# End of a sparse expert layer: rows of 14 experts added to the residual by accumulating indirect reads, rows of the last two by a 0/1 matrix product

**Profiler page.** The page is one execution under the profiler, slowest core; times in us unless marked ns, Lnnn a source line. Parts: engine busy times, 40 slices in busy tenths (PEclk is TensorE's granted clock), DMA queues, the critical chain, the costliest instruction groups (busy, mean ns, idle before and its releaser), DMA issues.

```text
span 847.2 us, 9404 instructions
## 1 busy us (share of the span) xinstructions
PE 766.0 (90%) x3758; PEld 588.1 (69%) x3758; DVE 591.1 (70%) x792; ACT 419.9 (50%) x467; POOL 83.6 (10%) x152
## 2 busy tenths in 40 slices
PE   2999999999999999899999945899999999999930
PEld 2468987889868888787768843677777777777620
DVE  5799999935274492733367364898889988899717
ACT  5544634232274230444262132677787778778601
POOL 5000110110000000000010002127100100000030
PEclk9999999999999999989999966999999999999965
DMA  9505145936947333402030672899999999999144
GB/s 244 203 8 188 36 147 120 139 117 252 341 149 266 132 128 120 176 24 99 1 100 25 257 314 81 303 382 367 339 388 395 404 393 381 398 406 427 71 140 188
DMA packets 45085, 183.21 MB, mean 216 GB/s; under 512 B 8496, under 2 KB 12656, under 8 KB 38576
## 3 DMA queue, kind: packets, MB, share of 16 engines
q1 hardware_dynamic: 36496, 155.46, 50.8%
q0 software_dynamic: 6608, 20.82, 7.5%
q10 hardware_dynamic: 1936, 6.31, 2.0%
HBM read 167.39 MB, written 19.12 MB: 220 GB/s over the span
## 4 chain that ended last, share of the span: by engine, by line
PE 75%; issue 11%; DVE 6%; DMA 5%; ACT 2%; POOL 0%; POOLq 0%; SPq 0%; DVEq 0%
PE bank L1550 71%; PE bank L1553 4%; DMA slot<-in_x_wkv_dram 2%; DMA hreg<-in_x_dram 1%; DMA greg<-z_d,idx_first 1%; DMA kvreg<-y_d,slot_i 1%; DVE slot_r L981 1%; DVE areg L981 1%; DVE areg_r L981 1%; DVE greg L981 0%; DVE hreg L1513 0%; DVE hreg L1512 0%; DVE ureg L981 0%; DVE kvreg L1522 0%; ACT slot_r L680 0%
## 5 line engine op out<-in xcount | busy, mean ns | idle before, releaser
L1550 PE MATMUL bank<-slot_r 128*128 128x512 f32 (+1 forms) x640 | 194.0, 370 | 0.8 <-DVE slot_r L981 0.8
L1550 PE MATMUL bank<-slot_r,greg_r 128*96 128x512 f32 (+1 forms) x416 | 154.0, 395 | 0.0
L1550 PEld LDWEIGHTS bank<-slot_r 128*128 128x128 f32 x640 | 116.1, 188 | 22.1 <-DVE slot_r L981 1.6
L981 DVE TENSOR_TENSOR slot_r<-slot,kvreg_r 128x2048 fp32r<-128x2048 f32 x48 | 109.7, 2287 | 19.4 <-ACT kvreg_r L870 18.9
L981 DVE TENSOR_TENSOR slot_r<-slot,ureg_r 128x2048 fp32r<-128x2048 f32 x48 | 109.5, 2285 | 13.3 <-ACT ureg_r L870 12.8
L870 ACT ACTIVATE kvreg_r<-slot 128x2048 fp32r<-128x2048 f32 x48 | 91.7, 1915 | 17.4 <-PE bank L1550 17.4
L870 ACT ACTIVATE ureg_r<-slot 128x2048 fp32r<-128x2048 f32 x48 | 91.8, 1914 | 16.1 <-PE bank L1550 16.1
L1550 PE MATMUL bank<-kvreg_r,greg_r 128*96 128x512 f32 x256 | 85.3, 405 | 4.2 <-DVE greg_r L981 4.2
L1550 PEld LDWEIGHTS bank<-slot_r,greg_r 128*96 128x96 f32 (+1 forms) x416 | 72.0, 173 | 24.1 <-issue 0.5
L981 DVE TENSOR_TENSOR slot_r<-slot,slot_r 128x2048 fp32r<-128x2048 f32 x34 | 76.2, 2286 | 14.1 <-ACT slot_r L680 13.9
L1550 PE MATMUL bank<-ureg_r,greg_r 128*96 128x512 f32 x256 | 83.1, 395 | 0.0
(11 more groups left out here) (252 smaller groups left out, 1137.0 us busy)
## 6 DMA issues: line engine op xcount, KB each, us to landing
slot<-in_exp_w_dram SPq DMA_DIRECT2D x48, 2048.0 KB, 17.0
slot<-in_w_in_dram SPq DMA_DIRECT2D x6, 2048.0 KB, 9.2
slot<-in_x_wkv_dram SPq DMA_DIRECT2D x4, 2048.0 KB, 9.5
y_d<-greg ACTq DMA_DIRECT2D x16, 384.0 KB, 9.8
gate_d<-greg POOLq DMA_DIRECT2D x16, 256.0 KB, 3.2
greg<-gate_d SPq DMA_DIRECT2D x2, 2048.0 KB, 9.1
slot<-in_w_out_dram SPq DMA_DIRECT2D x2, 2048.0 KB, 10.3
slot<-in_x_wq_dram SPq DMA_DIRECT2D x2, 2048.0 KB, 11.4
```

The costliest lines, as they stand in the source:

```text
L981: return V.tensor_tensor(out=o_, in0=a, in1=b, op=op)
L1550: return nc.tensor.matmul(o_, lhsT=l_, rhs=r_, start=first, stop=last)
```

**Old kernel.**

- median of 3 runs: 850.28 us (848.19 to 852.35)
- the profiled execution, its own time: 848.99 us
- its span in the profile: 847.2 us
- TensorE busy: 766.0 us (90%)
- VectorE busy: 591.1 us (70%)
- ScalarE busy: 419.9 us (50%)
- GpSimd busy: 83.6 us (10%)
- HBM read, written: 167.39 MB, 19.12 MB

**Reference program.**

```python
def hierarchical_moe(zn, ...):             # zn = rms_norm(h, norm_ffn), 512 x 1024
    # comb (512 x 16): weights of the top group's two best experts, else 0
    ...
    out = jnp.zeros_like(z)
    for e in range(N_EXPERTS):             # 16
        hid = jax.nn.silu(z @ w1[e]) * (z @ w3[e])
        out = out + comb[:, e:e + 1] * (hid @ w2[e])
    return out.reshape(b, s, d)

def reference(...):
    ...
    h = h + hierarchical_moe(rms_norm(h, norm_ffn[l]), ...)
    return rms_norm(h, norm_final)
```

**Change tried.** The results of experts 0 to 13 are multiplied with the gate of their slot as ScalarE drains them (`gws`, made by a small product `slot_gates`), and stored in `y_d` as before, which has one more row of zeros. When the last of the 14 is stored, GpSimd issues eight indirect reads with `compute_op=ALU.add` whose target is `h` itself; slots of later experts are turned to the row of zeros (`slot_e`), and the second read of a token tile waits for the first. The results of experts 14 and 15 stay on the chip: they are drained as rounded part and remainder (`turn_hi`, `turn_lo`), and TensorE multiplies them with a 0/1 matrix that puts each slot at its token (`selection`, transposed in iterations 4 and 6, `rows_back`); VectorE adds the sums from PSUM to `h`. `combine` falls away, the reciprocal root is made once for all four token tiles, and the output of the first tile is scaled by ScalarE. The last lower product writes banks 0 and 1. VectorE's first two splits ahead of the loop now wait until the first gather has been issued (`rows_asked`). The branches for overfull experts have their own rows (`yo_d`).

```diff
...
+N_TURN = 2
+N_BACK = NE - N_TURN
...
+        slot_e = sb("slot_e", [P, 2, NT], i32)
+        slot_o = sb("slot_o", [P, 2, NT], i32)
+        gws = sb("gws", [CAP, NE])
...
+        sel, sel_2 = (ar(at_, NT * CAP).rearrange("p (t c) -> p t c", t=NT) for at_ in (3660, 3100))
...
+        selT = [memreg_r[0:CAP, SEQ * i:SEQ * (i + 1)] for i in range(N_TURN)]
...
-        yg1, yg2 = ([r[:, 2048 * a + c * D:2048 * a + (c + 1) * D] for r in (kvreg, greg) for a in range(2)] for c in range(2))
...
-        y_d = nc.dram_tensor("y_d", [SLOTS, D], f32, kind="Internal").ap()
+        y_d = nc.dram_tensor("y_d", [N_BACK * CAP + 1, D], f32, kind="Internal").ap()
...
+        free_early = [chunk_slot(CHUNK_AT[1, N_BACK]), chunk_slot(CHUNK_AT[2, N_BACK - 1])]
+        y_slot = chunk_slot(CHUNK_AT[0, NE - 1])
...
+        yg = [[ring[f][:, D * t:D * (t + 1)] for t in range(NT)] for f in free_early]
+        yt_hi, yt_lo = ([ring_r[y_slot][0:CAP, D * (2 * i + x):D * (2 * i + x + 1)] for i in range(N_TURN)] for x in range(2))
+        y_banks = lambda e: (bank[0], bank[1]) if e == NE - 1 else (bank[4], bank[5])
+        SUM_BANKS = [(2, 3), (4, 5), (6, 7), (0, 1)]
...
+        SEL_AT = {4: 0, 6: 1}
...
             for n, (t, lo, hi) in enumerate(OUT_PARTS):
-                sp.wait_ge(out_ready, n + 1)
-                sp.dma_start(out[0, P * t:P * (t + 1), lo:hi], yg1[t][:, lo:hi]).then_inc(out_stored, 16)
+                if t == 0:
+                    sp.wait_ge(scaled_out, 1)
+                else:
+                    sp.wait_ge(out_ready, n)
+                sp.dma_start(out[0, P * t:P * (t + 1), lo:hi], yg[0][t][:, lo:hi]).then_inc(out_stored, 16)
...
+            pool.dma_start(y_d[N_BACK * CAP:, :].rearrange("o (p r) -> (o p) r", p=P), zeros[:, 0:D // P]).then_inc(zero_stored, 16)
+            pool.dma_start(yo_d[N_OVER * CAP:, :].rearrange("o (p r) -> (o p) r", p=P), zeros[:, 0:D // P]).then_inc(zero_stored, 16)
...
                 gather(e)
+                if e == 0:
+                    pool.sem_inc(rows_asked, 1)
                 if e == 5:
                     list_slots()
             pool.wait_ge(inv_loaded, 16)
+            pool.wait_ge(early_ready, 1)
+            for a in range(2):
+                pool.wait_ge(y_stored[a], 16 * N_BACK // 2)
+            for s in range(2):
+                for t in range(NT):
+                    if s:
+                        pool.wait_ge(back[0][t], 16)
+                    pool.indirect_dma_start(out=h[:, t, :], out_offset=None, in_=y_d,
+                                            in_offset=bass.IndirectOffsetOnAxis(ap=slot_e[:, s, t:t + 1], axis=0),
+                                            compute_op=ALU.add).then_inc(back[s][t], 16)
             pool.wait_ge(tiles_ready, 1)
...
-                pool.nop()
+                pool.wait_ge(all_stored, 1)
+                pool.wait_ge(rows_filled, 32)
+                for t in range(NT):
+                    for s in range(2):
+                        pool.indirect_dma_start(out=yg[s][t], out_offset=None, in_=yo_d,
+                                                in_offset=bass.IndirectOffsetOnAxis(ap=slot_o[:, s, t:t + 1], axis=0)).then_inc(back_o[t], 16)
...
-            pool.wait_ge(all_stored, 1)
-            pool.wait_ge(rows_filled, 32)
-            for t in range(NT):
-                pool.indirect_dma_start(out=yg1[t], out_offset=None, in_=y_d,
-                                        in_offset=bass.IndirectOffsetOnAxis(ap=slot_i[:, 0, t:t + 1], axis=0)).then_inc(back[t], 16)
-                pool.indirect_dma_start(out=yg2[t], out_offset=None, in_=y_d,
-                                        in_offset=bass.IndirectOffsetOnAxis(ap=slot_i[:, 1, t:t + 1], axis=0)).then_inc(back[t], 16)
...
@@ -907,8 +950,26 @@
                 if e >= 2:
                     act.wait_ge(y_stored[e % 2], 16 * (e // 2))
+                act.wait_ge(gws_ready, 1)
                 for n in range(2):
-                    act.activation(ysb[e % 2][:, HALF * n:HALF * (n + 1)], bank[4 + n][0:CAP, :], ACT.Copy).then_inc(y_drained, 1)
+                    act.activation(ysb[e % 2][:, HALF * n:HALF * (n + 1)], bank[4 + n][0:CAP, :], ACT.Copy,
+                                   scale=gws[:, e:e + 1]).then_inc(y_drained, 1)
+            def turn_hi(e):
+                i = e - N_BACK
+                for n in range(2):
+                    if e == NE - 1 and n == 0:
+                        act.wait_ge(last_half, 1)
+                    else:
+                        act.wait_ge(*product_done(2, e))
+                    if i == 0 and n == 0:
+                        act.wait_ge(*product_done(0, NE - 1))
+                    act.activation(yt_hi[i][:, HALF * n:HALF * (n + 1)], y_banks(e)[n][0:CAP, :], ACT.Copy,
+                                   scale=gws[:, e:e + 1]).then_inc(yt_rounded, 1)
+            def sel_drained(i):
+                act.wait_ge(sel_turned, i + 1)
+                act.activation(selT[i], bank[7][0:CAP, :], ACT.Copy).then_inc(selT_ready, 1)
...
-                if e > 0:
+                if 0 < e <= N_BACK:
                     y_out(e - 1)
                 if n0 is not None:
                     round_half(n0 + 3)
                 act.wait_ge(ht_filled, e + 1)
                 act.activation(ht_hi, bank[6][:, 0:4 * CAP].rearrange("p (k t) -> p k t", k=4), ACT.Copy).then_inc(ht_rounded, 1)
-                if e > 0:
+                if 0 < e <= N_BACK:
                     y_store(e - 1)
-            y_out(NE - 1)
-            y_store(NE - 1)
+                if e > N_BACK:
+                    turn_hi(e - 1)
+                if e in SEL_AT:
+                    sel_drained(SEL_AT[e])
             act.wait_ge(tiles_ready, 1)
             n_over = act.value_load(tile_i[0:1, N_OVER:N_OVER + 1], min_val=0, max_val=N_OVER)
-            act.wait_ge(y_stored[0], 8 * NE)
-            act.wait_ge(y_stored[1], 8 * NE)
+            turn_hi(NE - 1)
...
                 act.nop()
-            act.sem_inc(all_stored, 1)
             for t in range(NT):
                 act.wait_ge(combined, t + 1)
                 if t:
                     act.wait_ge(o_squared, t)
                 act.activation(ureg[:, 0:D], h[:, t, :], ACT.Square, scale=1 / 32, accum_out=ss_o[:, t:t + 1]).then_inc(o_squared, 1)
+            act.wait_ge(gained, 1)
+            act.wait_ge(o_rstd, 1)
+            act.activation(yg[0][0], yg[1][0], ACT.Copy, scale=rs_z[:, 0:1]).then_inc(scaled_out, 1)
...
             V.tensor_copy(idx_first[:, :], bank_of("index", 0)[0:CAP, 0:NE]).then_inc(dve_drained, 1)
+            for n in range(2):
+                ins = tt(turn_w[:, n, :, :], e64[1 + n], gw[:, n, :].unsqueeze(2).to_broadcast([P, NT, NE]), ALU.mult)
+            ins.then_inc(turn_w_ready, 1)
+            dve.wait_ge(rows_asked, 1)
             split_half(2)
             split_half(3)
...
+            dve.wait_ge(gws_filled, 1)
+            V.tensor_copy(gws[:, :], bank[7][0:CAP, 0:NE]).then_inc(gws_ready, 1)
+            dve.wait_ge(gws_ready, 1)
+            for n in range(2):
+                ins = V.tensor_copy(turn_m[:, n, :, :], e64[1 + n][:, :, N_BACK:NE])
+            link(ins)
...
+            def early_slots():
+                E, O = float(N_BACK * CAP), float(NE * CAP)
+                link(ts(moved, slot_f, E, ALU.min))
+                V.tensor_copy(slot_e[:, :, :], moved).then_inc(early_ready, 1)
...
+            def selection(i):
+                dve.wait_ge(at_rank_ready, 1)
+                if i:
+                    dve.wait_ge(sel_turned, i)
+                four = [P, NT, CAP]
+                link(tt(sel, at_rank_f[:, 0], turn_m[:, 0, :, i].unsqueeze(2).to_broadcast(four), ALU.mult))
+                link(tt(sel_2, at_rank_f[:, 1], turn_m[:, 1, :, i].unsqueeze(2).to_broadcast(four), ALU.mult))
+                tt(sel, sel, sel_2, ALU.add).then_inc(sel_ready, 1)
+            def turn_lo(e):
+                i = e - N_BACK
+                for n in range(2):
+                    dve.wait_ge(yt_rounded, 2 * i + n + 1)
+                    V.scalar_tensor_tensor(out=yt_lo[i][:, HALF * n:HALF * (n + 1)], in0=y_banks(e)[n][0:CAP, :], scalar=gws[:, e:e + 1],
+                                           in1=yt_hi[i][:, HALF * n:HALF * (n + 1)], op0=ALU.mult, op1=ALU.subtract).then_inc(yt_split, 1)
...
             for e in range(NE):
...
+                if e == 2:
+                    early_slots()
+                if e + 1 in SEL_AT:
+                    selection(SEL_AT[e + 1])
             dve.wait_ge(tiles_ready, 1)
             n_over = dve.value_load(tile_i[0:1, N_OVER:N_OVER + 1], min_val=0, max_val=N_OVER)
+            turn_lo(NE - 2)
+            turn_lo(NE - 1)
+            for s in range(2):
+                for t in range(NT):
+                    dve.wait_ge(back[s][t], 16)
             with dve.If(n_over > 0):
...
-            def combine(t):
-                dve.wait_ge(back[t], 32)
```

(145 more changed lines are left out.)

3 lines of the change are left out of this document (added).

**Estimate beforehand.** TensorE, never idle in the expert loop, was taken to set the pace there, followed by 35.4 us after its last product. Gains of 15.5 + 3.3 less 2 gave about 17 us: 833.5 us, range 828 to 842.

**Outcome.** Change in run time: -0.99%.

The changed kernel takes 842.24 us (median of 4 runs, 838.09 to 842.76) against 850.21 us before (4 runs): ratio 0.9901, 95% interval 0.9884 to 0.9918. It is faster by 8 us, or 1%, about half of what was forecast; the gain is clear of the noise, as the whole interval lies under 1. The median lies 0.24 us above the upper end of the stated range; by the ratio the time would be 841.9 us, just inside. The profiled execution took 842.76 us, its span is 840.6 us.

A forecast was written before the change was run, and what follows sets the result against it.

The forecast's parts named there:

- forecast gain behind the last product: Path from the last product's end at 811.8 us to the end at 847.2 us: ends near 831.5 us, some 15.5 us earlier.
- The reads are done near 812 us, just in time: Eight accumulating reads beside the last experts: start near 789 us, issues slowed by VectorE's splits, done near 812 us.
- the strongest way to a slower kernel: Accumulating reads take over three times as long as plain ones, land near 838 us, end about 854 us; slower: 0.05.
- the slow issue: GpSimd's issuing of the accumulating reads, slowed by VectorE's splits; allowed for only within the landing near 812 us.
- The first gather, issued without VectorE's splits beside it, saves 3.3 us: Ahead of the expert loop: the gather issued alone saves about 3.3 us, passed on to the end by the fully busy loop.
- About 1 us for the transposes of the 0/1 matrices in the loop: Added TensorE work in the expert loop, set against the gain at about 1 us.
- 1 us for branches and late stores: Branches and late stores, set against the gain at 1 us.
- First addition near 815.2 us: After the last product: drain and remainder about 1.4 us, four small products and a branch about 2 us, then VectorE adds.
- 16.3 us from the first addition to the end: Kernel's end: additions 5.5 us, gain product 1.3, root chain 2.4, outputs 3.9, last store 3.1, ending about 831.5 us.

**Why the kernel became faster, and by half of what was forecast.**

The main cause of the 8 us is that less work stands behind the first addition into `h`. Counted from the first addition to the end, the kernel before took 24.2 us and the changed one takes 16.8 us, 7.4 us less. The gates are now applied as ScalarE drains the results, and the rows of 14 experts are added by the reads themselves, so that VectorE has eight additions over 512 columns (4.87 us together) in place of eight passes over 1024 columns (1.28 us each) and a wait of 1.23 us between them; one chain for the reciprocal root takes the place of two of some 2.3 us; VectorE makes the outputs of three tiles in 3.81 us and not of four in 5.1 us. Against that stand a wait of 1.35 us for the last square sum and stores that end 1.3 us later. These pieces are read from the two traces; no run takes them apart.

The other half of the forecast gain behind the last product, a first addition 3.4 us after it and not 11.2 us, gave nothing. The drain, store and gather of the last results no longer follow the last lower product, yet the first addition comes 12.98 us after that product, and before it came 11.2 us after it: VectorE waits 11.48 us for the accumulating reads. With the reads and the waits for them left out, the first addition came 3.66 us after the product, 20.5 us lay behind it, and the kernel took 833.88 us against 842.24 us. So of 35.4 us behind the product the change took 14.9 us away and gave back 9.2 us to its own reads.

Added up from the traces, counted from the writing of the first indices: 7.4 us gained behind the first addition, 1.8 us lost ahead of it, and 1.6 us gained up to the end of the last product (0.3 us at the start, 2.2 us in the last product, 0.9 us lost in the loop), 7.2 us together. The medians differ by 8.0 us.

The steps of the forecast one by one:

- **The reads are done near 812 us, just in time: wrong, and this is the miss that matters.** This concerns the eight accumulating reads. They landed at 823.1 us; VectorE idled 11.48 us for them. Three terms were mis-sized. First, the rate: the forecast took the pace of the plain reads before, but with the addition the DMA engines moved 201 GB/s while fully busy, plain reads 336 GB/s before. The forecast had named this as the strongest way to a slower kernel, with reads over three times as long that land near 838 us; the mechanism came, at a rate 1.7 times lower and with a landing at 823.1 us. With plain reads of the same rows in the same place, their addition left out, the stretch behind the last product fell from 29.75 to 22.1 us. Second, the issue: the first three took 3.65, 2.22 and 6.01 us beside VectorE's splits of weights. With the last four splits cut to 64 columns each took 1.5 to 1.6 us and the stretch fell to 25.2 us. The two shares, 7.6 and 4.6 us, add up to more than the 9.2 us that the reads cost in all, so they overlap: each run takes away a part of the same wait. Third, the start: the store of expert 13 was issued at 787.84 us and landed 3.8 us later, so the reads began at 792.4 us and not near 789 us; what this alone cost was not measured.
- **The forecast named the slow issue and priced it too low.** It spoke of issues slowed by the splits but allowed for it in one number near 812 us. The profile of the kernel before had a gather whose issue took 4.36 us beside two splits, against 0.94 us for the next: that was the price.
- **The first gather, issued without VectorE's splits beside it, saves 3.3 us, which the expert loop passes on: wrong.** Counted from the writing of the gather's indices, the third expert's transposes came after 41.51 us before and after 41.21 us now: 0.3 us, no more than the kernels of the same loop differ among themselves (41.02 to 41.73 us). The signal that frees VectorE is given when GpSimd's queue has passed the gather on, and the split began 0.19 us ahead of it, so the gather took 2.98 us, against 4.36 us before and 0.99 us alone. The new products for the slots' gates then stood on TensorE for 2.5 us between the transposes and the first weight product, a term that the sum had not placed there; of them some 1.7 us fall where TensorE waited for VectorE before, so by estimate they cost 0.8 us. With VectorE's splits held back until the gather had landed, it took 0.99 us and still only 0.2 us more were left one expert later. TensorE is busy without a gap only from the third expert on; in the second iteration it waits 2.5 us for VectorE, before and after.
- **About 1 us for the transposes of the 0/1 matrices in the loop: it came out so, but one pair of traces doesn't settle it.** From the transposes ahead of the third expert to the last ones of `hid`, TensorE took 254.19 us against 253.27 us, 0.9 us more; in the kernels with a further edit it took 254.6 to 256.8 us. The other term set against the gain, 1 us for branches and late stores, came as 1.3 us of later stores at the end.
- **Not foreseen, a gain of 2.2 us in the last lower product.** ScalarE now rounds `hid`, the hidden rows of the last expert, ahead of draining expert 14, so that TensorE waits 1.17 us for it and not 1.81 us. The granted clock stays at 1.00 of full speed, 2.4 GHz, in 805 to 815 us; before it was 0.57 in 805 to 809 us, so mostly at the lower of its two levels, 1.2 GHz, after 1.00 in 801 to 805 us. From the transposes of `hid` to the end of the product it takes 7.47 us in place of 9.67 us, of which 0.64 us are the wait and the rest goes with the clock. The traces of four kernels with one more edit each show the same wait of 1.17 us and the clock at 1.00 behind it; that the wait decides it is likely and not tested.
- **First addition near 815.2 us, some 3.4 us after the last product, if nothing else holds it: right.** With the reads left out it was 3.66 us.
- **16.3 us from the first addition to the end: nearly right,** 16.8 us. Root chain (2.4 us) and outputs (3.81 us) came as forecast; the additions took 4.87 us in place of 5.5 us, and the stores 4.4 us in place of 3.1 us: SyncE issues all five in one row of 4.14 us from 833.67 us on, so that the last issue ends 1.6 us after the last output is made, before 0.4 us.

On the slow issue, the Trainium skill, "SBUF — State Buffer", section "Who interferes with whom", says that a VectorE instruction with at most one SBUF input, outside the two-port modes, does not contend with GpSimd, that a `tensor_tensor` with both inputs in SBUF contends with GpSimd's reads, and infers, from an earlier probe, that such a `tensor_tensor` leaves descriptor generation alone. The first statement agrees with this case: in the kernel with the short splits an issue beside a 96x512 pass with one input in PSUM took 1.53 us. The second fits as well: beside 128x2048 passes with both inputs in SBUF an issue took 6.01 us, and 1.5 to 1.6 us once the passes were cut to 64 columns. The inference does not hold for the issue of these indirect reads as a whole, and the measurement decides; which part of the issue waited was not taken apart.

What stays open: whether early reads would pay if VectorE's splits were placed elsewhere and the addition made by another engine; that was not tried. Nor was the shorter work behind the first addition tried without the early reads.

**What to carry to other kernels.**

A transfer that is moved off the path must still land by the time the shorter path needs it: work out its landing from its own start, the issue of each piece beside what the other engines do at that time, and the rate of this kind of transfer, and compare it with the new path, not with the old one. An accumulating read saves VectorE a pass, and here such savings were the whole gain behind the last product, but it moved only 0.6 of the bytes per second of a plain one here (201 against 336 GB/s), so it fits where there is slack of that size. A saving at the start of a pipelined loop counts only if it outlasts the first iterations, in which TensorE here still waited for another engine (of 1.5 us at the first transposes 0.3 us were left at the third expert).

**What the runs showed of the hardware that was not expected.**

- Indirect reads that add into SBUF: 200 to 201 GB/s with the DMA engines busy throughout, against 318 to 336 GB/s for plain ones of the same size; GpSimd takes 1.54 us to issue one, a plain one 0.94 us.
- VectorE passes with both inputs in SBUF hold up the issue of an indirect read on GpSimd, and it is done shortly after such a pass ends: the three long issues of accumulating reads ended 1.47, 1.43 and 1.41 us after the end of a pass (at 794.60, 797.17 and 803.50 us), for plain reads in the same place it was 0.8 to 0.9 us. A pass that began 0.28 us after the end of another did not hold up the first issue any longer: it ended 1.2 us into that pass. Beside 64-column passes an issue took 1.53 to 1.59 us.
- A semaphore that GpSimd raises right behind the start of an indirect read comes before the read has been prepared: VectorE, waiting for it, started 0.19 us ahead of the read's own record.
